# Copies and key loads out of the last attention group; the convolution's third projection one step behind, its taps over two blocks, the merge in two steps

### Which function is being tuned?

```python
z = jnp.einsum('btd,dn->btn', x, w_in)
gb, gc, hc = z[..., 0:D_CONV], z[..., D_CONV:2 * D_CONV], z[..., 2 * D_CONV:3 * D_CONV]
yc, conv_state = short_conv(gb, gc, hc, conv_prev, conv_w)   # u = gc * hc; gb * (w0 u[t-2] + w1 u[t-1] + w2 u[t])
for gi, (window, dil) in enumerate(ATTN_GROUPS):             # (128, 1), (512, 4), (2048, 16)
    ...                                                      # rotary q, k; banded attention o, lse
wts = jax.nn.softmax(jnp.stack(lses, axis=0), axis=0)
ya = wts[0][..., None] * outs[0]
for gi in range(1, N_GROUPS):
    ya = ya + wts[gi][..., None] * outs[gi]
gates = jax.nn.sigmoid(z[..., -2 * D_MODEL:] + b_gate)
mixed = gates[..., :D_MODEL] * (yc @ w_conv_out) + gates[..., D_MODEL:] * (ya @ w_attn_out)
x1 = layer_norm(ALPHA * x + mixed @ w_o, ln1_g, ln1_b)
hid = jnp.square(jax.nn.relu(x1 @ w_up))
x2 = layer_norm(ALPHA * x1 + hid @ w_down, ln2_g, ln2_b)
```

### Which lines change?

The order of the work and the buffers change in four places:

- Cache copies: the order loses those tied to the transposes of units 13 and 14, to the scores of units 17 and 20 and to the four convolution rounds; the output projection gets one more (8), the feed-forward part seven more (57 after 50, nominally every 7.2 us after 7.7).
- Of the first four key/value loads of the samples only two are issued when the projections are over. The third is issued in the convolution's first round, the fourth at the first sample score. The sample work begins at 20.0 instead of 14.0 nominal us.
- A convolution block's third projection (`cB`) is an item of its own behind the next item of the order (at once for a round's last block); VectorE's tap products go with it, and ScalarE's tap product (`act_tap`) comes after the next block's copy. The two `ct` buffers alternate by block, where before both served one block. The two columns that a block hands to the next are copied from SBUF (`halo`) instead of computed twice.
- The merge is split: maxima and differences (`MG`), the exponential (`ME`), the weights and GpSimd's part (`M2`), with `ME` and `M2` up to a unit later. The third group's maxima are kept in a tile of their own (`nm`), so that the maxima of a unit no longer wait for the merge of two units before.

The diff, without declarations, dispatch lines and the second half of the merge:

```diff
@@ -305,8 +306,8 @@
 
-        SAM_FROM, SAM_TAIL = 14.0, 30.0
-        MIX_COPIES, COPY_US = 50, 7.7
+        SAM_FROM, SAM_TAIL = 20.0, 30.0
+        MIX_COPIES, COPY_US = 57, 7.2
         COST = {"qk": 3.5, "v": 0.9, "kp": 3.5, "vp": 0.9, "c": 5.2, "c0": 0.3, "ct": 0.2}
...
@@ -339,13 +340,23 @@
             v = u - 16
-            groups += [[("PT", u - 1), ("S", u), ("RB", v)], [], [("PV", u - 1)] + ([("MG", v - 1)] if v >= 1 else []), [("YT", v - 2)] if v >= 2 else []]
-        groups += [[("PT", 23)], [("PV", 23), ("MG", 7), ("YT", 6)], [], [], []]
+            groups += [[("PT", u - 1)] + ([("ME", v - 2)] if v >= 2 else []) + [("S", u)], [("M2", v - 2), ("RB", v)] if v >= 2 else [("RB", v)],
+                       [("PV", u - 1), ("MG", v - 1)], [("YT", v - 2)] if v >= 2 else []]
+        groups += [[("PT", 23), ("ME", 6)], [("M2", 6), ("PV", 23), ("MG", 7)], [("ME", 7)], [("M2", 7), ("YT", 6)], [], [], []]
         fill = []
         for i in range(4):
             fill += [("c0", i), ("c", i, 0)] + ([("ct", i - 1)] if i > 0 else []) + [("c", i, bi) for bi in range(1, NB)]
         P4AT = len(L)
-        rest = spread(groups, fill, lambda x: COST[x[0]]) + [("ct", 3)]
+        rest, late = [], []
+        for x in spread(groups, fill, lambda x: COST[x[0]]) + [("ct", 3)]:
+            rest.append(x)
+            rest += late
+            late = []
+            if x[0] == "c":
+                late = [("cb",) + x[1:]]
+                if x[2] == NB - 1:
+                    rest += late
+                    late = []
         for f in range(8):
...
@@ -355,7 +366,7 @@
             sam += [[("sv", bt, q)] for q in range(3)] + [[("sv", bt, 3), ("so", bt)]]
-        COST.update(S=2.2, PT=1.8, PV=1.0, YT=0.4, MG=0, RB=0, g=4.7)
+        COST.update(c=3.5, cb=1.7, S=2.2, PT=1.8, PV=1.0, YT=0.4, MG=0, ME=0, M2=0, RB=0, g=4.7)
         total = sum(COST[x[0]] for x in rest)
...
@@ -919,8 +941,13 @@
                 elif x[0] == "c":
-                    act_c(*x[1:])
-                    if x[1:] == (0, 1):
+                    _, i, bi = x
+                    act_hs(6 * i + bi + 1, ("cH", i, bi), BLOCKS[bi][1])
+                    if due:
+                        act_tap(*due)
+                    due = (i, bi)
+                elif x[0] == "cb":
+                    if x[1:] == (0, 0):
                         act_qbd()
...
@@ -994,10 +1024,12 @@
                 for blk in range(2):
-                    act.activation(P[:, blk, h, :], bank[:, 256 * blk:256 * blk + 256], AF.Exp, bias=o_tile(u)[:, blk, 260 + h:261 + h], scale=SCALE).then_inc(S["ex"], 1)
+                    act.activation(P[:, blk, h, :], bank[:, 256 * blk:256 * blk + 256], AF.Exp, bias=m_tile(u)[:, blk, h:h + 1], scale=SCALE).then_inc(S["ex"], 1)
 
         def act_o(u):
             g, _ = u_info(u)
+            if u >= 18:
+                act.wait_ge(S["mgp"], 5 * (u - 18) + 5)
             for blk in range(2):
...
@@ -1026,37 +1058,37 @@
 
+        def act_hs(m, key, n):
+            if m >= 2:
+                act.wait_ge(S["uu"], m - 1)
+            act.wait_ge(S["mm"], B.end(key))
+            act.copy(hsb[m % 2][:, 0:n], ps[B.bank(key)][:, 0:n]).then_inc(S["hs"], 1)
+
         def act_c0(i):
-            h0 = 6 * i
-            if h0 >= 2:
-                act.wait_ge(S["uu"], h0 - 1)
-            act.wait_ge(S["mm"], B.end(("cH0", i)))
-            act.copy(hsb[h0 % 2][:, 0:2], ps[B.bank(("cH0", i))][:, 0:2]).then_inc(S["hs"], 1)
+            act_hs(6 * i, ("cH0", i), 2)
             if i > 0:
                 act.wait_ge(S["cv"], 10 * i)
                 act.wait_ge(S["ust"], i)
             act.wait_ge(S["mm"], B.end(("cS", i)))
             act.copy(us[:, :, 0:2], ps[B.bank(("cS", i))][:, 0:32].rearrange("p (n j) -> p n j", j=2)).then_inc(S["us"], 1)
 
-        def act_c(i, bi):
-            t0, n = BLOCKS[bi]
-            hk = 6 * i + bi + 1
+        def act_tap(i, bi):
             k = NB * i + bi
-            if hk >= 2:
-                act.wait_ge(S["uu"], hk - 1)
-            act.wait_ge(S["mm"], B.end(("cH", i, bi)))
-            act.copy(hsb[hk % 2][:, 0:n], ps[B.bank(("cH", i, bi))][:, 0:n]).then_inc(S["hs"], 1)
-            act.wait_ge(S["uu"], hk + 1)
-            if k > 0:
-                act.wait_ge(S["yc"], k)
-            if t0 >= TP:
+            c0 = ct[k % 2]
+            act.wait_ge(S["uu"], 6 * i + bi + 2)
+            if k >= 2:
+                act.wait_ge(S["yc"], k - 1)
+            if bi == 4:
+                n = TS
                 act.wait_ge(S["us"], i + 1)
-                act.activation(ct[0][:, 0:n].rearrange("p (n t) -> p n t", t=8), us[:, :, 0:8], AF.Copy, scale=cw[:, 3 * i:3 * i + 1]).then_inc(S["c0"], 1)
+                act.activation(c0[:, 0:n].rearrange("p (n t) -> p n t", t=8), us[:, :, 0:8], AF.Copy, scale=cw[:, 3 * i:3 * i + 1]).then_inc(S["c0"], 1)
                 if i > 0:
                     act.wait_ge(S["mm"], B.end(("cU", i - 1)))
                 act.copy(ust.rearrange("p (n j) -> p n j", j=2), us[:, :, 8:10]).then_inc(S["ust"], 1)
             else:
-                act.activation(ct[0][:, 0:n], ux[bi % 2][:, 0:n], AF.Copy, scale=cw[:, 3 * i:3 * i + 1]).then_inc(S["c0"], 1)
+                if bi > 0:
+                    act.wait_ge(S["halo"], 3 * i + bi)
+                act.activation(c0, ux[bi % 2][:, 0:512], AF.Copy, scale=cw[:, 3 * i:3 * i + 1]).then_inc(S["c0"], 1)
 
...
@@ -1267,33 +1303,41 @@
 
-        def dve_merge(v):
+        def dve_merge_max(v):
             o = O3[v % 2]
-            m = 6 * v
             b4 = o[:, :, :, 260:264]
+            w4 = w3.rearrange("p (g j h) -> p g j h", g=3, j=2)
+            m3 = mgm.rearrange("p (j h) -> p j h", j=2)
+            own = nm[:, v % 2]
+            dve.wait_ge(S["d_rb%d" % (v % 2)], 32 * (v // 2 + 1))
+            dve.wait_ge(S["st"], 4 * (v + 16) + 4)
+            if v > 0:
+                dve.wait_ge(S["mgp"], 5 * (v - 1) + 3)
+            dve.tensor_tensor(m3, b4[:, 1], b4[:, 2], ALU.min).then_inc(S["mg"], 1)
+            dve.wait_ge(S["mg"], 7 * v + 1)
+            dve.tensor_tensor(m3, m3, own, ALU.min).then_inc(S["mg"], 1)
+            dve.wait_ge(S["mg"], 7 * v + 2)
+            dve.tensor_tensor(w4[:, 0], m3, own, ALU.subtract)
+            dve.tensor_tensor(w4[:, 1], m3, b4[:, 1], ALU.subtract)
+            dve.tensor_tensor(w4[:, 2], m3, b4[:, 2], ALU.subtract).then_inc(S["mg"], 1)
...
@@ -1303,40 +1347,52 @@
             dve.wait_ge(S["hs"], 6 * i + 1)
-            dve.tensor_tensor(ux[0][:, 0:2], ps[B.bank(("cC0", i))][:, 0:2], hsb[(6 * i) % 2][:, 0:2], ALU.mult).then_inc(S["uu"], 1)
-
-        def dve_c(i, bi):
+            dve.tensor_tensor(ux[0][:, 0:2], ps[B.bank(("cC0", i))][:, 0:2], hsb[6 * i % 2][:, 0:2], ALU.mult).then_inc(S["uu"], 1)
+
+        def dve_u(i, bi):
             t0, n = BLOCKS[bi]
-            k = NB * i + bi
-            hk = 6 * i + bi + 1
-            kC, kB = ("cC", i, bi), ("cB", i, bi)
-            dve.wait_ge(S["mm"], B.end(kC))
-            dve.wait_ge(S["hs"], hk + 1)
+            m = 6 * i + bi + 1
+            kC, h = ps[B.bank(("cC", i, bi))], hsb[m % 2]
+            if 0 < bi < 4:
+                dve.wait_ge(S["uu"], m)
+                if bi > 1:
+                    dve.wait_ge(S["c0"], NB * i + bi - 1)
+                    dve.wait_ge(S["cv"], 2 * (NB * i + bi - 1))
+                dve.tensor_copy(ux[bi % 2][:, 0:2], ux[(bi - 1) % 2][:, 512:514]).then_inc(S["halo"], 1)
+            dve.wait_ge(S["mm"], B.end(("cC", i, bi)))
+            dve.wait_ge(S["hs"], m + 1)
             if t0 >= TP:
                 v3 = lambda a: a.rearrange("p (n t) -> p n t", t=8)
                 if i > 0:
                     dve.wait_ge(S["ust"], i)
-                dve.tensor_tensor(us[:, :, 2:10], v3(ps[B.bank(kC)][:, 0:n]), v3(hsb[hk % 2][:, 0:n]), ALU.mult).then_inc(S["uu"], 1)
-                s1, s2 = us[:, :, 1:9], us[:, :, 2:10]
-                c0, c1 = v3(ct[0][:, 0:n]), v3(ct[1][:, 0:n])
-                dve.wait_ge(S["us"], i + 1)
+                dve.tensor_tensor(us[:, :, 2:10], v3(kC[:, 0:n]), v3(h[:, 0:n]), ALU.mult).then_inc(S["uu"], 1)
             else:
                 if i > 0 and bi == 1:
                     dve.wait_ge(S["mm"], B.end(("cT", i - 1)))
-                m = dve.tensor_tensor(ux[bi % 2][:, 2:2 + n], ps[B.bank(kC)][:, 0:n], hsb[hk % 2][:, 0:n], ALU.mult)
-                if bi < 3:
-                    m = dve.tensor_tensor(ux[(bi + 1) % 2][:, 0:2], ps[B.bank(kC)][:, n - 2:n], hsb[hk % 2][:, n - 2:n], ALU.mult)
-                m.then_inc(S["uu"], 1)
+                dve.tensor_tensor(ux[bi % 2][:, 2:2 + n], kC[:, 0:n], h[:, 0:n], ALU.mult).then_inc(S["uu"], 1)
+
+        def dve_c(i, bi):
+            t0, n = BLOCKS[bi]
+            k = NB * i + bi
+            kB = ("cB", i, bi)
+            c0 = ct[k % 2]
+            if t0 >= TP:
+                s1, s2 = us[:, :, 1:9], us[:, :, 2:10]
+                c0 = c0[:, 0:n].rearrange("p (n t) -> p n t", t=8)
```

(79 more changed lines are left out.)

### Where does the old version spend its time?

The page is one execution under the profiler, slowest core; times in us unless marked ns, Lnnn a source line. Parts: engine busy times, 40 slices in busy tenths (PEclk is TensorE's granted clock), DMA queues, the critical chain, the costliest instruction groups (busy, mean ns, idle before and its releaser), DMA issues.

```text
span 1262.8 us, 22483 instructions; the slowest of 8 cores (1248.2 to 1262.8 us)
## 1 busy us (share of the span) xinstructions
PE 1119.7 (89%) x7256; PEld 572.6 (45%) x7256; DVE 699.4 (55%) x1218; ACT 446.6 (35%) x908; POOL 260.5 (21%) x246
## 2 busy tenths in 40 slices
PE   3999998984787775999999798999999999998995
PEld 1556674562333332444444343444444444443443
DVE  2464557743654653544545978445362727364778
ACT  0214455453233332333422566331314050413343
POOL 4463323301322242001000343100000000001332
PEclk9999999987887978999999998999999999999999
DMA  9976857999969658979976861899999999999942
GB/s 162 192 135 154 177 153 151 191 181 175 165 121 162 118 110 141 162 142 165 162 137 162 210 187 54 131 160 167 167 164 167 167 167 169 168 165 163 217 161 117
DMA packets 59285, 199.51 MB, mean 158 GB/s; under 512 B 6338, under 2 KB 18882, under 8 KB 53668
## 3 DMA queue, kind: packets, MB, share of 16 engines
q0 software_dynamic: 17344, 70.82, 39.1%
q1 hardware_dynamic: 26768, 103.31, 37.0%
q10 hardware_dynamic: 15060, 23.93, 6.7%
HBM read 249.12 MB, written 106.89 MB: 282 GB/s over the span
## 4 chain that ended last, share of the span: by engine, by line
PE 68%; DMA 13%; DVE 6%; issue 5%; ACT 4%; POOL 3%; ACTq 0%; DVEq 0%; POOLq 0%
PE ps L885 18%; PE ps L604 17%; PE ps L868 17%; PE ps L638 4%; PE ps L848 3%; DMA arena<-osc 3%; PE ps L755 2%; PE ps L662 2%; DMA k2048p<-arena 2%; DMA arena<-wao 2%; DMA knew<-arena 2%; DMA arena<-wdn 2%; DMA arena<-kv 2%; ACT arena L997 1%; PE ps L656 1%
## 5 line engine op out<-in xcount | busy, mean ns | idle before, releaser
L604 PE MATMUL ps<-arena 128*128 128x512 bf16 (+3 forms) x1824 | 350.9, 349 | 38.2 <-DMA arena<-xmt 20.2
L604 PEld LDWEIGHTS ps<-arena 128*128 128x128 bf16 x1824 | 162.1, 101 | 216.1 <-issue 85.3
L885 PE MATMUL ps<-arena 128*128 128x512 bf16 x1088 | 240.3, 381 | 6.1 <-DMA arena<-wdn 3.8
L868 PE MATMUL ps<-arena 128*128 128x512 bf16 (+1 forms) x1280 | 244.0, 350 | 0.9 <-ACT arena L1136 0.9
L1146 ACT ACTIVATE arena<-ps 128x512 f32<-128x512 f32 (+1 forms) x160 | 82.9, 529 | 251.2 <-PE ps L868 250.5
L868 PEld LDWEIGHTS ps<-arena 128*128 128x128 bf16 x1280 | 115.4, 98 | 123.2 <-issue 4.4
L1457 DVE TENSOR_TENSOR arena<-ps,arena 128x512 f32<-128x512 f32 x204 | 139.9, 690 | 50.2 <-DVE arena L1457 26.0
L885 PEld LDWEIGHTS ps<-arena 128*128 128x128 bf16 x1088 | 106.3, 98 | 133.8 <-issue 9.2
L1445 DVE TENSOR_TENSOR arena<-arena 128x512 bf16<-128x512 f32 (+1 forms) x80 | 52.1, 651 | 153.1 <-ACT arena L1146 153.1
L997 ACT ACTIVATE arena<-ps,arena 128x256 bf16<-128x256 f32 x192 | 75.3, 475 | 110.3 <-DVE arena L1260 97.7
L1360 DVE TENSOR_TENSOR arena<-ps,arena 128x512 f32<-128x512 f32 x64 | 41.4, 687 | 103.0 <-PE ps L755 89.7
(11 more groups left out here) (137 smaller groups left out, 1098.2 us busy)
## 6 DMA issues: line engine op xcount, KB each, us to landing
kv2048s<-c SPq DMA_DIRECT2D x64, 1020.0 KB, 23.6
arena<-kv POOLq DMA_DIRECT2D x24, 1024.0 KB, 17.7
kv512s<-c SPq DMA_DIRECT2D x16, 1008.0 KB, 13.3
arena<-xm ACTq DMA_DIRECT2D x17, 512.0 KB, 6.6
y<-arena SPq DMA_DIRECT2D x17, 512.0 KB, 2.7
arena<-wup POOLq DMA_DIRECT2D x8, 1024.0 KB, 20.1
arena<-wdn POOLq DMA_DIRECT2D x8, 1024.0 KB, 20.1
osc<-arena ACTq DMA_DIRECT2D x16, 264.0 KB, 5.5
```

Of the source, the lines that this page charges most:

```text
L604: m = pe.matmul(ps[B.bank(key)][:, 0:n], w[:, kc, :], xsrc[:, kc, tok], start=(kc == 0), stop=(kc == KC - 1))
L868: m = pe.matmul(ps[B.bank(x)][:, 0:n], wup_t[G % 2][:, kc, fi * 128:(fi + 1) * 128], x1B[bi][:, kc, :], start=(kc == 0), stop=(kc == KC - 1))
L885: m = pe.matmul(ps[B.bank(key)][:, :], hid[sl % 2][bi][:, fi, tt % 4 * 128:tt % 4 * 128 + 128], wdn_t[sl % 2][:, fi, hf * 512:(hf + 1) * 512],
```

### How fast was the old version?

| | |
|---|---|
| time, median of 3 | 1275.54 us (1271.98 to 1276.38) |
| the profiled execution: its own time, span of its slowest core | 1263.86 us, 1262.8 us |
| spans of the eight cores | 1248.2 to 1262.8 us |
| TensorE busy | 1119.7 us (89%) |
| VectorE, ScalarE, GpSimd busy | 699.4 us, 446.6 us, 260.5 us |
| DMA moved | 199.51 MB, mean 158 GB/s |

### Faster or slower?

Slower: a run takes 2.2% more time than it did.

The changed kernel took 1297.28 us (median of 4 runs, 1290.48 to 1298.71) against 1273.76 us before (4 runs, 1266.33 to 1276.38): a ratio of 1.0218, 95% interval 1.0182 to 1.0254. It is 2.2% slower.

What follows compares the result with a forecast made beforehand. It took the attention stage as held by DMA engines full at both ends, waits and a serial ScalarE/VectorE chain, TensorE not full. Gains 13, 6 and 12 us, less 7 lost: 24 off 1275.5, so 1252 us, 8 in 10 between 1238 and 1271.

Steps and rivals of the forecast that it cites:

- The first wait of TensorE: Last attention group: the first sample score's 14.4 us wait for its keys would nearly all go, gaining 13 us.
- the wait for the attention output weights: First gate block after the attention group: half to two thirds of its 9.7 us wait would go, gaining 6 us.
- The third projection a step behind, two tap buffers and a divided merge: Convolution between attention units, 345 to 480 us: about a third of TensorE's idle time would go, gaining 12 us.
- The late copies: End of the kernel: eight copies moved there, going out until about 1247 us ahead of output stores, would lose 7 us.
- The rival: Attention chain paces the stage, giving only 10 us; late copies hold last stores by 20: 1285 us. Chance of slower: 0.11.

### Why was the prediction wrong?

The forecast was 1252 us, a gain of 24 us; the measurement is a loss of 2.2%, from 1273.76 to 1297.28 us. The main cause is the second half of the merge, put up to a unit later: it costs 2.1%, 25 us by the trace. With the copies back at their old places and all else changed, the kernel took 1.0048 times the time before; with the merge run in one go at its old place besides, 0.984. The second cause is the eight copies moved to the end. They cost 1.7% by the ratios (1.0218 against 1.0048), but only 11 us by the times as they stand, as the two kernels were not timed side by side; moved alone in the kernel before, and timed beside it, they cost 1.1%, 14 us. On the other side, again by the ratios and with intervals that touch, the third projection a step behind gives 0.9% and the key loads and sample work together 0.65%. With the 1.7 for the copies, these four add up to 2.2%, the loss that was measured.

- **The first wait of TensorE, for the samples' first keys, was to go, for 13 us.** The wait went: 14.4 us before, none in the change, 2.4 us with the copies back. The time did not come back whole. With the key loads and the sample start as before as well, the wait was 13.4 us and the kernel took 1.0113 instead of 1.0048 times the time before, which is about 8 us.
- **Half to two thirds of the wait for the attention output weights was to go, for 6 us.** It fell from 9.7 to 1.0 us in the slowest cores, more than forecast. But a wait for gate weights appeared that the kernel before does not have, 3.8 to 11.2 us on each of the eight cores, and the gates took 6.5 us longer. With the copies back it was still 1.4 to 6.9 us. What held these weights up was not isolated.
- **The third projection a step behind, two tap buffers and a divided merge were to take a third of the idle time in the middle, for 12 us.** This is the step that failed: 15 us were lost there. The projection a step behind does what was said: with the merge in one go, the stretch between the first and the last convolution state transpose is 115.4 us instead of 125.4. The later merge has the opposite sign and puts 25 us in. I took the divided merge as a relief for VectorE and did not ask who waits for the merge's end. ScalarE issues the next read-back, which overwrites what the merge reads; in the new order it stands directly behind the last merge step, and the convolution's copies stand behind it. ScalarE idled 8.2, 6.9 and 8.3 us for it in three units looked at, against at most 1.6 us in the same stretch with the merge in one go. TensorE waited 12.7 us for the same last step, and not at all with the merge in one go. That kernel also divides the merge; only its place is the old one. The merge in one go is not free either: once in that stretch ScalarE stood 11.6 us for the merge's maxima.
- **The late copies were to cost 7 us.** The mechanism was seen (stores in the same queue behind the copies, the last copy near the end of the span), and the size was too small. From the output projection to the end the mean of the cores is 599.4 us with the copies late and 582.0 with them back, 17.4 us; net of what the emptier attention stage gives, 11 to 22 us are left. I counted only how late the last copy would go out, and set it at 1247 us, where it was 1267. What cost more is that each copy in the queue waits for the landing of the third before it, and an output store behind it waits too. In the slowest cores the first store came 31 us later (1206.4 after 1175.5 us, 3 us of it a later start of that part), ScalarE stood 33.3 us for one of its four output buffers (7.0 us before, 18.0 to 21.7 us on the four longer cores with the copies back), and TensorE was busy 6.6 of 20 us where it had been full.
- **The rival** that was set down, a stage that gives only 10 us and a tail that loses 20, was near the tail's 17 to 22 us. The stage gave nothing net: the output projection began 5.4 us later than before.

Order of the queue or bytes? Both. With the output stores issued from another engine's queue, and the copies as late as in the change, ScalarE's wait fell to 3.2 us at most and the hole in TensorE's work was gone, but only 6.6 of the tail's 17.4 us came back (in the time 6 us as it stands, 17 by the ratios). The last copy then went out at 1279.1 us; by the shortest landing seen, 8.7 us, it landed about 27 us after TensorE's last matmul, at the end of the span. The Trainium skill, page "DMA: Bandwidth & Descriptors", section "Issuing engines are not separate DMA queues", says that transfers started by different engines run on the same 16 DMA engines and interleave, so that a second issuer saves only the time that starting a transfer takes. The trace agrees as far as the DMA engines go: their share was 1.03 to 1.04 from 1200 to 1262 us with the stores moved, and 0.96 to 1.04 from 1200 to 1240 us with all in one queue, so a second issuer found no free ones. It differs in what was saved: here that was a store's place behind waiting copies in one engine's program (the first store went out at 1171.0 us instead of 1206.4, slowest cores), and not the issue time of some 0.6 us.

### What carries over to other kernels?

Work that is moved off a busy stage lands in some queue. Ask not only whether there is room in bytes but what stands behind it in program order, and whether anything there is needed soon: here stores that free buffers stood behind copies that nothing in the kernel waits for before its end.

When the second half of a long operation is put later, look for every engine that waits for its last step, and for what stands behind that wait. A wait that was over before it was reached (the read-back's, with the merge a unit earlier) costs next to nothing, and some 7 to 8 us per unit once the order brings the two together.

A change with several parts should be measured part by part. The kernel with the third projection a step behind and the later sample work and key loads, but with the copies and the merge at their old places, is 1.6% faster than the one it started from; all parts together are 2.2% slower.

### What was not expected of the hardware?

The granted clock falls with the hole: TensorE's mean granted clock was 0.72 and 0.68 in the two stretches of 20 us in which it was busy for 6.6 and 9.5 us, so it stood at 1.2 instead of 2.4 GHz for a part of them; it was 1.00 in the stretches before and after. The hole is paid again in the matmuls behind it: the two groups of 16 that follow TensorE's pauses of 19.4 and 4.5 us took 5.2 and 5.3 us, and the next one 3.6. Here that is some 3.5 us in all.

The cores of one execution split into two groups. From the output projection to the end four cores of the changed kernel (0, 2, 5, 7) took 603.1 to 607.0 us and the others (1, 3, 4, 6) 593.2 to 594.9 us. With the copies put back it was 576.6 to 578.3 us for 0, 2, 5, 6 and 586.3 to 587.0 us for the rest. Each time there is one core of either kind in the pairs 0-1, 2-3, 4-5 and 6-7, and it is not always the same one. The change did not bring this. In its profiled execution the kernel before took 576.8 to 579.4 us on all eight cores, but in its 19 executions beside the experiments the spans of the two cores of a pair always differ, by 5.5 to 22 us, much as in the change (6 to 24 us). The execution that the forecast was read from was an unusually even one. Why one core of a pair falls behind is not shown by any run here.
